# A transformer layer on eight cores: its two blocks of code made one, its feed-forward weights converted to bf16 in DRAM ahead of time, and another order of the work on every engine

## The chip, the cores and the metric

The kernel runs on the eight NeuronCores of one Trainium2 chip. The input is a batch of 4 sequences of 8192 tokens. A core takes one half (4096 tokens) of one sequence; no core talks to another. Each core has five engines that run programs of their own and meet in semaphores: PE (TensorE, matmuls), DVE (VectorE), ACT (ScalarE), POOL (GpSimd) and SP (which here only issues DMAs). The metric is the device time of the slowest core in microseconds (us).

## The reference, cut to what matters

```python
h = rmsnorm(x, norm_pre_mix)
aq, ak, av, mq, mk, mv, mo, mi, mf, gates = split(h @ w_in)        # 1024 -> 4360 columns
aq, ak = rope(aq), rope(ak)                                        # 8 query heads, 2 key/value heads of 64
attn_out = sliding_window_attention(aq, ak, av, sinks)             # window 128, blocks of 128
mq, mk = silu(causal_depthwise_conv(concat(mq, mk), conv_w, conv_b))
cell = mlstm_chunkwise(mq, mk, mv, mi + b_i, mf + b_f)             # 4 heads, chunks of 128, a state from chunk to chunk
mlstm_out = sigmoid(mo) * head_rmsnorm(cell)
merged = sigmoid(g_attn) * (attn_out @ w_attn_branch) + sigmoid(g_mlstm) * (mlstm_out @ w_mlstm_branch)
x = x + rmsnorm(merged @ w_out, norm_post_mix)
h2 = rmsnorm(x, norm_pre_ffn)
gate, up = split(h2 @ w_ffn_in)                                    # 1024 -> 2 x 2816
x = x + rmsnorm((silu(gate) * up) @ w_ffn_out, norm_post_ffn)
```

All inputs are float32. The kernel's matmuls read bf16, so every weight is converted on its way.

## The kernel before

The unit of work is a chunk g of 128 tokens; two chunks make a pair t of 256 tokens. A core first needs the mLSTM state at the start of its own half, so it works through three stages.

**The opening and the first half (steps s = -2 to 15).** For the 16 pairs of the other half (tensor `xp`) only keys, values and gates of the mLSTM are computed, and the state is carried along. Step s prepares pair t = s + 2 (normalise, transpose, project keys and gates, convolve) and finishes pair s (values, state). Steps 14 and 15 also begin the core's own first pair, number 16. The order on each engine is written out by hand: the functions `pe_mix`, `dve_mix`, `act_mix`, `pool_mix` and `sp_mix` each hold a loop over s with calls such as `proj_kvg` (key, value and gate projection), `proj_mqk` (the projections that `conv` convolves), `head` (multiply a chunk by its reciprocal norm into bf16), `turn_h` (transpose it on PE), `state_in`/`state`. Weights come into four float32 staging buffers (`stg`: `mergedT`, `prb`, `xr0`, `xr1`) in pieces of 512 KB and are converted: the first eight pieces (`first`: gates, mLSTM keys, mLSTM values, the last four of them for the values) by DVE in `load_first`, the other 44 (`later`) by POOL in `cast`, two in each step. The last eight of those, w_out's (`Wo`), are left for step 16: four `cast`s behind each of the two calls of `band`.

**The main stage (s = 16 to 33).** Step s does attention and mLSTM for pair s, the projections for pair s + 1, the gates and branch projections (`gates`, `branches`, `merge`, `merge_add`) for pair s - 1, and the output projection (`proj_out`, `square_o`, `rstd_o`, `scale_out`, `residual`) for pair s - 2. In each half of a step, PE's `turn_mo` needs `cell_out` on DVE, which needs `cell_scale` on POOL, which needs `cell_floor` on DVE, which needs `square_n` on ACT. PSUM's eight banks are handed out by `take`: banks 0 to 5 in a ring, 6 and 7 for `proj_out` and `cell_num`. Results are stored to `out` in DRAM.

**The feed-forward stage.** It is a second block of code, with a barrier of all engines between the two. It runs over 8 tiles of 512 tokens. A tile is, on PE, 22 column blocks of 128 (jb; 8 matmuls for gate, 8 for up: `g_use`, `u_use`), and then 8 output groups of 22 matmuls. Its weights fill the same SBUF space (`arena`) as all weights of the main stage. They come in 33 pieces of 512 KB of bf16 (22 of w_ffn_in, of which column blocks jb and jb + 1 need pieces jb and jb + 1; 11 of w_ffn_out) by DMAs that POOL issues and that convert from float32 on the way. Four of them (`EARLY`) are issued at the end of step 32, the others during tile 0, at most eight in flight.

## Time and profile before

| | us |
|---|---|
| median of 3 runs | 2222.1 (2219.03 to 2504.52) |
| the profiled execution | 2217.91 |
| its span on the slowest core (core 0) | 2216.4 |
| spans of all cores | 2207.2 to 2216.4 |
| mean granted clock of PE, share of full speed | 0.966 to 0.976 |

The span is the time from the first to the last instruction of a core; what lies around it is 1.5 us here. All readings below are of core 0. "Busy" is the time in which an engine executes; issuing a DMA, waiting on a semaphore and branching don't count. PE overlaps its matmuls, so a busy PE isn't always at its peak.

### The profile page before, as it was taken

How to read it: one execution, taken by the hardware profiler on the slowest of the kernel's cores; microseconds unless marked ns; L12 is line 12 of the kernel's file. 1: busy time of each engine (PE TensorE's matmuls, PEld its weight loads, DVE VectorE, ACT ScalarE, POOL GpSimd, SP SyncE). 2: the span in 40 equal slices, each digit the busy share in tenths (PEclk: the TensorE clock that was granted, in tenths of full speed). 3: DMA queues.
4: the chain of work that ended last, by engine and by line, in shares of the span. 5: the costliest groups of instructions: out<-in, count | busy, mean ns of one | idle time of the engine just before them, and what ended most of it. 6: DMA issues, size and time to landing. Idle time of an engine off the chain costs nothing. (4 is left out here: it accounts for less than half of the span.)

```text
span 2216.4 us, 45029 instructions; the slowest of 8 cores (2207.2 to 2216.4 us)
## 1 busy us (share of the span) xinstructions
PE 2025.3 (91%) x13801; PEld 1164.6 (53%) x13801; DVE 983.3 (44%) x2455; ACT 832.3 (38%) x1906; POOL 945.9 (43%) x1342
## 2 busy tenths in 40 slices
PE   2788759999999999999999696999999999999998
PEld 2555436666666666666666242444444444444443
DVE  4788656666666666666653120222212221212111
ACT  3777434555555555555543120222222221212111
POOL 3887685666666666666664321102020202020202
PEclk7999889999999999999999897999999999999999
DMA  7555231111111111110221996202020202020201
GB/s 212 168 167 170 79 100 41 61 59 60 60 60 52 59 60 60 60 60 2 89 77 39 167 152 109 96 11 104 1 105 11 104 10 105 10 96 20 75 2 58
DMA packets 77688, 168.03 MB, mean 76 GB/s; under 512 B 8208, under 2 KB 36368, under 8 KB 77328
## 3 DMA queue, kind: packets, MB, share of 16 engines
q1 hardware_dynamic: 51584, 147.85, 20.7%
q0 software_dynamic: 25872, 17.30, 6.1%
q8 instruction: 120, 1.97, 0.4%
q14 instruction: 112, 0.92, 0.1%
HBM read 148.87 MB, written 33.55 MB: 82 GB/s over the span
## 5 line engine op out<-in xcount | busy, mean ns | idle before, releaser
L325 PE MATMUL PS<-hT,arena 128*128 128x256 bf16 (+1 forms) x2816 | 347.3, 276 | 0.5 <-DVE arena L1043 0.5
L1861 PE MATMUL PS<-arena,f_actT 128*128 128x512 bf16 x1408 | 312.7, 384 | 19.6 <-DMA arena<-w_fo 19.4
L1925 DVE TENSOR_TENSOR f_actT<-f_sg,PS 128x512 bf16<-128x512 bf16 x176 | 120.8, 687 | 464.0 <-PE PS L1819 413.5
L1819 PE MATMUL PS<-hT,arena 128*128 128x512 bf16 x1408 | 310.2, 379 | 17.4 <-PEq L1652 9.3
L325 PE MATMUL PS<-arena,hT 128*128 128x512 bf16 (+2 forms) x1800 | 304.6, 311 | 19.4 <-ACT hT L807 16.2
L1819 PE MATMUL PS<-f_h2T,arena 128*128 128x512 bf16 x1408 | 306.5, 379 | 0.0
L325 PEld LDWEIGHTS PS<-hT,arena 128*128 128x128 bf16 x2816 | 274.7, 99 | 56.2 <-issue 4.7
L1889 ACT ACTIVATE f_sg<-PS 128x512 bf16<-128x512 f32 x176 | 104.3, 596 | 366.3 <-PE PS L1819 365.8
L1861 PEld LDWEIGHTS PS<-arena,f_actT 128*128 128x128 bf16 x1408 | 138.5, 98 | 192.5 <-issue 30.0
L1819 PEld LDWEIGHTS PS<-hT,arena 128*128 128x128 bf16 x1408 | 134.1, 96 | 185.9 <-issue 24.2
L1819 PEld LDWEIGHTS PS<-f_h2T,arena 128*128 128x128 bf16 x1408 | 137.3, 98 | 163.3
L325 PEld LDWEIGHTS PS<-arena,hT 128*128 128x128 bf16 x1800 | 145.8, 100 | 130.9 <-issue 37.5
L1936 DVE SCALAR_TENSOR_TENSOR f_r<-PS,f_yst,f_gains 128x512 f32<-128x512 f32 x64 | 45.1, 747 | 310.7 <-POOL f_yst L1788 310.7
L840 ACT ACTIVATE arena<-PS 128x512 bf16<-128x512 f32 x128 | 76.2, 595 | 240.6 <-PE PS L325 240.6
L1786 POOL TENSOR_TENSOR f_yst<-f_yst 128x1 f32<-128x1 f32 x32 | 6.2, 193 | 368.9 <-ACT f_h L1904 368.9
L1780 POOL TENSOR_SCALAR f_hst<-f_hst 128x1 f32<-128x1 f32 x28 | 5.3, 190 | 352.8 <-ACT f_h L1872 352.8
L1144 DVE SCALAR_TENSOR_TENSOR cacc<-PS,convw_s,cacc 128x256 f32<-128x256 f32 x288 | 139.3, 484 | 31.8 <-DVE cacc L1142 0.9
L1904 ACT ACTIVATE f_h<-PS 128x512 bf16<-128x512 f32 x64 | 38.2, 597 | 302.4 <-PE PS L1861 302.4
L1523 POOL TENSOR_TENSOR mergedT<-prb 128x256 bf16<-128x256 f32 x128 | 98.6, 770 | 84.6 <-DVE prb L1243 84.6
L325 PE MATMUL PS<-arena 128*128 128x256 bf16 x1024 | 133.6, 274 | 0.0
L325 PE MATMUL PS<-arena,mergedT 128*128 128x512 bf16 x512 | 118.7, 386 | 10.4 <-DVE rsq L1257 7.1
L1243 DVE SCALAR_TENSOR_TENSOR prb<-arena,PS 128x512 f32<-128x512 bf16 x128 | 87.6, 684 | 57.9 <-PE PS L325 32.0
(165 smaller groups left out, 2968.8 us busy)
## 6 DMA issues: line engine op xcount, KB each, us to landing
xb<-xp SPq DMA_DIRECT2D x32, 512.0 KB, 4.0
xb<-xm SPq DMA_DIRECT2D x32, 512.0 KB, 4.8
xr<-xm SPq DMA_DIRECT2D x32, 512.0 KB, 4.7
out<-xr SPq DMA_DIRECT2D x32, 512.0 KB, 4.3
f_xr<-out SPq DMA_DIRECT2D x32, 512.0 KB, 3.8
out<-f_xr SPq DMA_DIRECT2D x32, 512.0 KB, 2.6
f_xh<-out SPq DMA_DIRECT2D x28, 512.0 KB, 4.8
arena<-w_fi POOLq DMA_DIRECT2D x22, 512.0 KB, 28.9
```

The source lines that it names most:

```text
L325: ins = e.matmul(out_ap, lhsT=l, rhs=r, start=(i == 0), stop=(i == n - 1))
L840: e.activation(out=tg[i % 2][:], in_=P[:, 0:2 * T1], func=AF.Tanh, scale=0.5).then_inc(f, 1)
L1144: ins = STT(out=y, in0=P[:, 1 + j:1 + j + T1], scalar=convw[:, m, j:j + 1], in1=y, op0=ALU.mult, op1=ALU.add)
L1243: STT(out=pr[i % 2], in0=tg[i % 2][:], scalar=1.0, in1=P[:, :], op0=ALU.add, op1=ALU.mult).then_inc(f, 1)
L1523: TT(out=mergedT[:, ob, :], in0=pr[i % 2][:, 0:T1], in1=pr[i % 2][:, T1:2 * T1], op=ALU.add).then_inc(mg_done, 1)
L1786: after(e.tensor_tensor(out=s[:, 2:3], in0=s[:, 0:1], in1=s[:, 1:2], op=ALU.add))
L1819: ins = e.matmul(RING[u % NR], lhsT=l, rhs=r, start=(i == 0), stop=(i == n - 1))
L1861: ins = e.matmul(RING[u % NR], lhsT=actT[:, jb, c * 128:(c + 1) * 128], rhs=Wfo[:, jb, nh * 512:(nh + 1) * 512], start=(jb == 0), stop=(jb ...
L1889: e.activation(out=sg[jb % 2][:], in_=RING[u % NR], func=AF.Silu).then_inc(rfree[u % NR], 1)
L1904: e.activation(out=h2[:, nh * 512:(nh + 1) * 512], in_=RING[u % NR], func=AF.Square, accum_out=yst[:, g % 8, nh:nh + 1]).then_inc(yssq, 1)
L1925: e.tensor_tensor(out=actT[:, jb, :], in0=sg[jb % 2][:], in1=RING[u % NR], op=ALU.mult).then_inc(rfree[u % NR], 1)
L1936: e.scalar_tensor_tensor(out=r2[nh], in0=RING[u % NR], scalar=yst[:, g % 8, 3:4], in1=gains2[:, 1, nh * 512:(nh + 1) * 512], op0=ALU.mult, ...
```

## The change

1. The two blocks of code become one: each engine goes on from its part of the main stage to its part of the feed-forward stage without a barrier. PE's first feed-forward groups wait for the PSUM banks instead, and the last `proj_out` takes banks 4 and 5.
2. In steps 17 to 27 of the main stage POOL issues three DMAs in each (`convert`), DRAM to DRAM, which write the 33 pieces as bf16 into a tensor `w_bf`. SP loads them from there, without a conversion: six in step 33, as soon as the last gate and branch matmuls are done, the others in tile 0 between the loads of tokens.
3. w_out is no longer staged and cast: in step 16 POOL issues four DMAs that convert on the way (`load_o`).
4. 12 of the 15 constants are loaded from ACT's queue, and ACT's first two `square_x` no longer wait for the constants.
5. DVE casts only the first four pieces before its first step and the four pieces of the mLSTM values inside it. POOL's `cast`s: none in steps -2 and -1, two in steps 0 to 11, three in steps 12 to 15.
6. The order of calls is changed in the loops of PE, DVE, ACT and POOL.

The core of the diff:

```diff
+    w_bf = nc.dram_tensor("w_bf", [NJB + NJB // 2, 128, 2048], BF16, kind="Internal").ap()
...
-        EARLY = 4
+        EARLY = 6
...
-            dst, src = wpieces[i]
-            e.dma_start(out=dst, in_=src).then_inc(w2_in[i % NW], 16)
+            e.dma_start(out=wpieces[i][0], in_=half_copy(i)).then_inc(w2_in[i % NW], 16)
...
+            NCA = 3
...
-                k = min(left - 8, 2)
+                k = min(left, 0 if s < 0 else 3 if s >= 12 else 2)
...
-                        P, B, f = take(("out", g, nh), 6 + nh)
+                        P, B, f = take(("out", g, nh), (6 if g < NX - 1 else 4) + nh)
...
+                    if s == NT + 1:
+                        e.wait_ge(wb_out, 16 * NPC)
+                        for ob in (6, 7):
+                            for kind in ("X", "Y"):
+                                b, u = at[kind, NT - 1, ob]
+                                e.wait_ge(full[b], u + 1)
+                        for i in range(EARLY):
+                            load_w(e, i)
...
+                for dst, src in consts[NCA:]:
+                    e.dma_start(out=dst[:], in_=src).then_inc(const_in, 16)
+                square_x(0)
+                square_x(1)
                 e.wait_ge(const_in, ALL_CONST)
                 e.wait_ge(prep_p, 1)
                 e.wait_ge(prep_d, 1)
-                square_x(0)
-                square_x(1)
...
-                load_first()
+                load_first(0, NF1)
...
+                    if s == -2:
+                        load_first(NF1, NF)
...
+                def load_o(q):
+                    e.dma_start(out=Wo[:, 2 * q:2 * q + 2, :], in_=w_o_v[:, 2 * q:2 * q + 2, :]).then_inc(wo_in, 16)
...
+                def convert(i):
+                    if i < NPC:
+                        e.dma_start(out=half_copy(i), in_=wpieces[i][1]).then_inc(wb_out, 16)
...
-                    if s == NP:
-                        for j in range(load_at[s][0], load_at[s][0] + 4):
-                            cast(j)
...
+                    if NP < s < NT:
+                        convert(3 * (t - NP - 1))
                     if b:
                         cell_scale(2 * t)
...
-        TP_AT = [5, 10, 15, 20]
+        SQ_AT = [6, 10, 14, 18]
+        H2_AT = [7, 11, 15, 19]
+        TP_AT = [9, 13, 17, 21]
+        W_AT = [EARLY, 18, 23, NPC]
...
                             load_h(g0 + NS + c)
+                            if ti == 0 and c:
+                                for i in range(W_AT[c - 1], W_AT[c]):
+                                    load_w(e, i)
```

DVE in the opening, before (g counts the chunks; `mergedT`, `prb`, `xr0`, `xr1` are the staging buffers, x4 and x2 are repetitions, `gb0` is written by the first step's `kvg`, `cacc` by `conv`, and `arena<-xb2` is `head`):

```order
L1043 TENSOR_SCALAR arena<-xr0,gpre_s 128x256 x4
L1043 TENSOR_SCALAR arena<-xr1,gpre_s 128x256 x4
L1043 TENSOR_SCALAR arena<-mergedT,gpre_s 128x512 x2
L1043 TENSOR_SCALAR arena<-prb,gpre_s 128x512 x2
L1043 TENSOR_SCALAR arena<-xr0,gpre_s 128x512 x2
L1043 TENSOR_SCALAR arena<-xr1,gpre_s 128x512 x2
L1077 TENSOR_TENSOR gb0<-PS2,bif_s 128x8
L1077 TENSOR_TENSOR gb0<-PS3,bif_s 128x8
L1055 TENSOR_SCALAR arena<-xb2,xrs 128x1024
```

The same place in the changed kernel:

```order
L1059 TENSOR_SCALAR arena<-xr1,gpre_s 128x256 x4
L1093 TENSOR_TENSOR gb0<-PS2,bif_s 128x8
L1093 TENSOR_TENSOR gb0<-PS3,bif_s 128x8
L1158 TENSOR_SCALAR cacc0<-PS4,convw_s,convb_s 128x256
L1160 SCALAR_TENSOR_TENSOR cacc0<-PS4,convw_s,cacc0 128x256 x3
L1071 TENSOR_SCALAR arena<-xb2,xrs 128x1024
L1158 TENSOR_SCALAR cacc1<-PS5,convw_s,convb_s 128x256
L1160 SCALAR_TENSOR_TENSOR cacc1<-PS5,convw_s,cacc1 128x256 x3
L1117 TENSOR_TENSOR ab0<-PS0,gb0 128x8
L1118 COPY ab0<-PS0 128x8
L1071 TENSOR_SCALAR arena<-xb0,xrs 128x1024
L1059 TENSOR_SCALAR arena<-mergedT,gpre_s 128x512 x2
```

The four casts of 128x512 pieces that stood ahead of the first `kvg` now begin behind the step's second `head`.

POOL in step 16, first half, before (the two kinds of AFFINE_SELECT are `band`, `T2g` is written by `cell_scale`):

```order
L1482 AFFINE_SELECT arena<-arena 128x512
L1426 TENSOR_SCALAR arena<-mergedT 128x1024
L1426 TENSOR_SCALAR arena<-prb 128x1024
L1426 TENSOR_SCALAR arena<-xr0 128x1024
L1426 TENSOR_SCALAR arena<-xr1 128x1024
L1434 TENSOR_SCALAR xrs<-xst 128x1
L1435 TENSOR_TENSOR xrs<-xrs,nhalf 128x1
L1455 TENSOR_TENSOR qkr0<-rsk0 128x128
L1507 TENSOR_TENSOR nsc<-nsc,nhalf 128x4
L1513 TENSOR_SCALAR T2g<-tmo,nsc 128x128 x4
```

And in the changed kernel:

```order
L1504 AFFINE_SELECT arena<-arena 128x512
L1449 DMA arena<-w_o 128x2x1024 x2
L1456 TENSOR_SCALAR xrs<-xst 128x1
L1457 TENSOR_TENSOR xrs<-xrs,nhalf 128x1
L1477 TENSOR_TENSOR qkr0<-rsk0 128x128
L1533 TENSOR_TENSOR nsc<-nsc,nhalf 128x4
L1539 TENSOR_SCALAR T2g<-tmo,nsc 128x128 x4
```

Two DMA issues stand where four casts stood; the second half of the step changes in the same way.

SP at the end of the main stage, before (`out<-xr` are the last stores; then come the barrier and the feed-forward stage):

```order
L710 DMA out<-xr0 128x1024
L710 DMA out<-xr1 128x1024
L1652 UNCONDITIONAL_BRANCH
L1940 UNCONDITIONAL_BRANCH
L1738 DMA f_idb2<-idb 128x128
L1739 DMA f_gains2<-gains 128x2048
L1749 DMA f_xr0<-out 128x1024
```

And in the changed kernel:

```order
L166 DMA arena<-w_bf 128x8x256 x6
L716 DMA out<-xr0 128x1024
L716 DMA out<-xr1 128x1024
L1748 DMA f_idb2<-idb 128x128
L1749 DMA f_gains2<-gains 128x2048
L1759 DMA f_xr0<-out 128x1024
L1759 DMA f_xr1<-out 128x1024
L1754 DMA f_xh0<-out 128x1024
L1754 DMA f_xh1<-out 128x1024
L166 DMA arena<-w_bf 128x8x256 x12
```

Six weight loads moved ahead of the last two stores, the branches are gone, and the next twelve loads stand behind six other transfers.

## Rows read from the trace of the kernel before

**Rows 1.** Busy time by stretch (windows), core 0

```profile
core 0: us, PE busy (x) PEld busy (x) DVE busy (x) ACT busy (x) POOL busy (x), PEclk, DMA share, GB/s
0.00:60.00 60.00, 19.76 (x140) 14.40 (x140) 26.57 (x88) 19.57 (x33) 19.43 (x34) 0.74 0.76 211
60.00:223.00 163.00, 131.91 (x1164) 83.94 (x1164) 132.33 (x420) 122.89 (x234) 136.76 (x148) 0.95 0.56 166
275.00:333.00 58.00, 33.54 (x270) 19.59 (x268) 31.72 (x90) 21.31 (x59) 48.04 (x49) 0.79 0.30 95
333.00:1185.50 852.50, 827.95 (x7239) 574.33 (x7238) 547.94 (x1461) 424.84 (x1119) 531.38 (x806) 1.00 0.18 56
1243.70:1397.50 153.80, 126.08 (x559) 53.29 (x560) 24.13 (x32) 27.46 (x49) 37.07 (x52) 0.89 0.91 144
```

**Rows 2.** DVE's timeline in the opening: start us, length us, instruction, idle before

```profile
12.06 0.17 DVE L1264 TENSOR_SCALAR convw_s<-convw_s 128x16 f32<-128x16 f32 x1 [10.52 <-DMA pair_s<-pair]
...
19.62 2.19 DVE L1043 TENSOR_SCALAR arena<-xr,gpre_s 128x256 bf16<-128x256 f32 x8
...
33.60 0.88 DVE L1043 TENSOR_SCALAR arena<-xr,gpre_s 128x512 bf16<-128x512 f32 x2 [2.53 <-DMA xr<-w_in]
...
48.83 0.26 DVE L1077 TENSOR_TENSOR gb<-PS,bif_s 128x8 f32<-128x8 f32 x2
```

**Rows 3.** First half: PE's timeline (two `turn_h`) and one POOL cast

```profile
70.27 0.62 PE L338 MATMUL PS<-idb_s,arena 128*128 128x128 bf16 x8
...
209.08 0.62 PE L338 MATMUL PS<-idb_s,arena 128*128 128x128 bf16 x8
...
137.55 3.23 POOL L1422 TENSOR_SCALAR arena<-mergedT,gpre_s 128x512 bf16<-128x512 f32 x2
```

**Rows 4.** DVE's waits, 70 to 222 us: total us, times, longest

```profile
DVE arena L1055 <- POOL xrs L1435: 5.2, 10, 1.0
```

**Rows 5.** Timelines of PE, POOL and DVE, steps 14 and 16

```profile
247.18 0.58 PE L362 MATMUL PS<-idb_s,qkr 128*128 128x128 bf16 x4 [3.08 <-POOL qkr L1461]
...
304.37 0.59 PE L438 MATMUL PS<-idb_s,mo_out 128*128 128x128 bf16 x4 [11.28 <-DVE mo_out L1232]
...
330.81 0.58 PE L438 MATMUL PS<-idb_s,mo_out 128*128 128x128 bf16 x4 [9.33 <-DVE mo_out L1232]
...
292.25 5.49 POOL L1426 TENSOR_SCALAR arena<-xr 128x1024 bf16<-128x1024 f32 x2
...
329.80 0.75 DVE L1232 TENSOR_TENSOR mo_out<-T2g,PS 128x256 bf16<-128x256 bf16 x2 [4.11 <-POOL T2g L1513]
```

**Rows 6.** PE's waits, 335 to 1185 us

```profile
PE PS L438 <- DVE mo_out L1232: 14.4, 15, 2.7
```

**Rows 7.** POOL's timeline in step 25

```profile
871.83 1.03 POOL L1507 TENSOR_TENSOR nsc<-nsc,nhalf 128x4 f32<-128x4 f32 x1 [2.88 <-DVE nsc L1222]
```

**Rows 8.** PE's timeline, the last output projections and tile 0

```profile
1221.05 3.61 PE L325 MATMUL PS<-arena,mergedT 128*128 128x512 bf16 x16 [1.98 <-POOL mergedT L1523]
1228.12 6.31 PE L325 MATMUL PS<-arena,mergedT 128*128 128x512 bf16 x16 [3.46 <-DVE rsq L1257]
1243.69 15.73 PE L1819 MATMUL PS<-hT,arena 128*128 128x512 bf16 x64 [9.26 <-PEq L1652]
...
1397.73 2.54 PE L1819 MATMUL PS<-f_h2T,arena 128*128 128x512 bf16 x11
```

**Rows 9.** The chain of waits: starts of tiles 2 and 3

```profile
1514.87 20.72 PE PS L1819 x96
...
1630.61 20.72 PE PS L1819 x96
```

**Rows 10.** DMA queues, 1176 to 1400 us, and 22 to 30 us

```profile
q0 software_dynamic: 25872, 17.30, 60.7%
...
DMA packets 1026, 2.12 MB, mean 266 GB/s; under 512 B 62, under 2 KB 62, under 8 KB 1026
```

**Rows 11.** POOL's timeline: four DMA issues of converting loads

```profile
1220.74 3.81 POOL L157 DMA_DIRECT2D arena<-w_fi  x4
```

287 lines of the change are left out of this document (141 added, 146 removed).

## The prediction

> **What bounds the kernel now.** Read the busy times by stretch first [rows 1]. From 333 to 1185 us PE is busy 828.0 of 852.5 us at full clock: this stretch can lose at most 24.5 us. Behind tile 0 PE works without a gap: tile 2 starts at 1514.87 and tile 3 at 1630.61, so a tile takes 115.7 us [rows 9], and nothing in the change touches that. What is left are four stretches where PE isn't the bound: the opening (19.8 us of PE work in 60), the first half (60 to 223: PE, DVE and POOL all near 81 to 84% busy), step 16 (275 to 333: PE 33.5 of 58 while POOL is at 48.0), and tile 0 (153.8 us for a tile of 115.7, DMA share 0.91, clock down to 0.89). Between the last two groups of matmuls and tile 0 there is also a hole of 9.26 us in front of the feed-forward block [rows 8]. So the argument goes place by place, and since each of these places lies on the path of every later one, the gains add.
>
> **The last output projections, the barrier and tile 0.** Before, the last `proj_out` starts at 1228.12 after waiting 3.46 us for banks 6 and 7, and its 16 matmuls take 6.31 us instead of 3.61 since PE's clock has fallen [rows 8]. It gets banks 4 and 5 now, so it follows its predecessor (1221.05 + 3.5 = 1224.5) and ends at about 1228.1. The feed-forward stage may start there if pieces 0 and 1 are in: SP issues six loads at about 1219 (the last `branches`, 2 us ahead of the row at 1221.05), and at 266 GB/s, which the queue of plain loads reached in the opening [rows 10], 512 KB take 2.0 us, so all six are in by 1233 and the first two by 1226. Start 1228.1 instead of 1243.69: **-15.6 us**. Then tile 0. The converting DMAs moved 17.30 MB in 60.7% of 224 us, 136 us or 4.1 us a piece [rows 10]; PE wants two pieces in every 6.9 us (two column blocks), and the last piece comes long after PE wants it. As plain bf16 loads a piece takes 2.0 us, under the 3.45 that PE leaves. What stays exposed is the start of the second batch: SP passes the last store first. Before, 9.26 us passed from the end of the last `proj_out` to tile 0, most of it for that store [rows 8]; so SP goes on at about 1228.1 + 9.3 = 1237, issues six transfers of together 3.0 MB (11.5 us at 266 GB/s) and then piece 6, which lands at about 1251, piece 7 at 1253. PE reaches column block 6 at 1228.1 + 6 x 3.45 = 1248.8 and waits for both until 1253: 4 us. Then the loads run ahead. Tile 0 takes 115.7 + 4 instead of 1397.73 - 1243.69 = 154.0: **-34.5**. Together -50; bounds -54 (no wait) and 0 (a piece still costs 4.1 us, see the rivals). The loads are nearer to the plain rows, as they leave from the same queue.
>
> **Step 16.** PE stands 11.28 and 9.33 us before the two `turn_mo` [rows 5]. In the first half POOL's four casts (two take 5.49) lie between `band` and `cell_scale`; they go, 11.0 us for two DMA issues of 0.95 (3.81 for four [rows 11]). What is late next: ACT's `square_n` and the chain behind it, some 3.5 us after PE is through. In the second half DVE had waited 4.11 us for POOL [rows 5]; only that goes, since before `cell_out` DVE still has its conversions and convolutions to do. 11.3 - 3.5 + 4.1 = 11.9, and about 1 us from matmuls that no longer run at half clock after the holes: **-13** (bounds -9 and -19).
>
> **The opening.** The 8 casts for the mLSTM keys end at 21.8; the first `kvg` follows the values' casts at 34.4, which had waited for pieces to trickle in [rows 2]. Now it follows at once; the four casts (0.88 each) come back inside the step: -12.6 + 3.5 = -9.1. The constants were in at 12.06, with SP's 15 issues in a row; spread over two queues, and with ACT's squares ahead of that wait, `head` starts about 4 us earlier. And the two first steps lose their four POOL casts of 3.2 us [rows 3], behind which `rstd_x` and so DVE's `head` wait; 14.4 us for the first step (34.4 to 48.83) has room for 4 of that. Sum **-17** (bounds -10: only the casts' move; -21). DMA bandwidth, at 0.76 of the engines' share [rows 1], is the cover that this needs: the four value pieces must land by about 27 us.
>
> **The first half.** A step takes (209.08 - 70.27)/11 = 12.6 us [rows 3]. Of that DVE idles about 1 us; 5.2 us over the stretch is `head` waiting for POOL [rows 4], and `head` now stands behind a convolution. I take 0.3 us a step: **-4** (bounds -9 and +3, since reordering an engine at 81% may also add a wait). Steps 12 to 15 have three casts: POOL, busy 136.8 of 163 us, gets 3.2 us more in each. Steps 12 and 13 grow by about 2, step 15 by 1, step 14 is long enough: **+5** (bounds 0 and +8). In step 14 `turn_qk` no longer follows its projection directly, and 3.08 us of PE's wait [rows 5] can go: **-3** (0 to -4).
>
> **The main stage.** PE waits 14.4 us in 15 waits before `turn_mo` [rows 6], of 24.5 us that it is idle in all. `cell_floor` now stands ahead of `head` on DVE (0.74 us), and the output gate's projection comes earlier. That brings `cell_out` just in time: **-12** (bounds -16 and +8). The additions: three DMA issues of 0.95 us a step on POOL for eleven steps. The first stands ahead of `cell_scale`, where POOL has idled 2.88 us [rows 7]: covered. The second delays `merge_add` and, three calls on, `diagonal` by about 1 us, which still comes as PE gets there; without that cover it would cost up to 1 us x 11. The DRAM-to-DRAM traffic, three pieces of 4.1 us of the engines in 57 us, adds 0.2 to a share of 0.18 [rows 1]; x loads have a step of slack. SP's new wait for the conversions is met five steps before; behind it stand only the last two stores.
>
> The Trainium skill, page "DMA: Bandwidth & Descriptors", section "SWDGE vs HWDGE vs iDMA", says that GpSimd writes the descriptors of its DMAs into SBUF state from which VectorE locks it out in its two-port mode. In the trace before, the four issues stand beside an almost idle DVE [rows 11], so no row here shows it; by that rule the three issues would stretch while DVE is 64% busy, and with double their length the sum would lose up to 11 us.
>
> **The sum.** -50 - 13 - 17 - 4 + 5 - 3 - 12 = -94. On the profiled execution 2217.9 - 94 = 2123.9; the median of the runs, 2222.1, lies 4.2 above it: **2128 us**.
>
> **The rivals.**
> (a) The new order only moves waits: main stage, first half and step 14 give nothing, and the opening gives 10. 2128 + 12 + 4 + 3 + 7 = 2154. For it: in the first half three engines are over 80% busy, and an order written by hand can trade one wait for another. Against it: the one wait that repeats in the main stage is named, and what delays it moves. A stretched issue on POOL ends here as well. 0.20.
> (b) The reload isn't hidden: narrow rows (512 bytes) cost the plain loads what they cost the converting ones, 4.1 us. 27 pieces from 1251 on end at 1360, where they end now; tile 0's start is earlier, its end isn't. 2128 + 50 = 2178. Against it: opening loads with rows of 2 and 4 KB at 266 GB/s; for it: none of them had rows of 512 bytes. 0.08.
> (c) Slower than before: a DRAM-to-DRAM DMA holds POOL until much of it has moved. Its places are the three `convert`s of a step: two stand ahead of a `cell_scale`, where up to 2.9 us are covered [rows 7] and PE waits one for one beyond, one ahead of `merge_add` and `diagonal` without cover. An issue that holds POOL for D costs (D - 2.9) + D + (D - 2.9) in a step; 94 us are eaten from D = 4.8, which is little more than the 4.1 that a piece takes to move, and with two pieces' time, 8.2 us, the sum is 11 x 18.8 = 207: 2335. Against it: four issues in 3.81 us [rows 11], with the transfers themselves far from done. 0.03.
> (d) More than forecast: opening -21, main stage -16, first half -9, step 16 -19. 2128 - 19 = 2109, and with the reload never waited for 2105. 0.09.
>
> **How the numbers follow.** The forecast has 0.60. Its own range is 2112 to 2145; (a) reaches to 2165, (d) to 2104. The range 2104 to 2165 leaves out (b), (c) and the edges, under 2 in 10. About 2% is what a measurement of this kernel tells from no change: 2177.7. Faster by more: the forecast, (a), (d) and half of (b), 0.93; the same 0.04; slower 0.03.
>
> **What the profile of the changed kernel would show.** The second step's `kvg` at 30 to 33 us on DVE; steps of 12.3 us in the first half, two of 14 near its end; under 9 us of PE's wait before the two `turn_mo` of step 16; main steps of 56.4 us instead of 57.4; the first feed-forward matmul directly behind the last output projection; tile 0 of 118 to 122 us with one wait near its column block 6; POOL issues of about 1 us. I would be wrong if the steps of the main stage got longer, if issues on POOL took several us, or if tile 0 still waited in its second half.

## The result, and the profile after

The changed kernel is faster: ratio to before 0.9764, 95% interval 0.9736 to 0.9792. The runs compared took 2167.5, 2167.8 and 2169.3 us, some 53 us less than the kernel before; 2128 was forecast, with a range of 2104 to 2165. Some executions, the profiled one among them, had one half of the chip's cores at a lower granted clock and took 2376 us or more, so the readings are from core 5, which is of the other half; its span is 2171.3 us.

First the busy times by stretch, which answer to [rows 1]: opening, steps 1 to 11, step 16, steps 17 to 31, tile 0. PEclk is PE's granted clock as a share of full speed; a stretch at 0.5 runs at half of it.

```profile
core 5: us, PE busy (x) PEld busy (x) DVE busy (x) ACT busy (x) POOL busy (x), PEclk, DMA share, GB/s
0.00:62.84 62.84, 28.46 (x207) 19.37 (x207) 32.45 (x108) 27.88 (x48) 14.68 (x36) 0.99 0.67 193
62.84:216.10 153.26, 122.70 (x991) 77.76 (x991) 113.42 (x363) 106.61 (x198) 121.49 (x129) 0.88 0.53 152
283.84:333.53 49.69, 33.20 (x272) 19.39 (x269) 31.31 (x94) 20.47 (x56) 33.42 (x43) 0.87 0.40 79
333.53:1180.33 846.80, 830.01 (x7247) 574.53 (x7246) 550.58 (x1461) 422.79 (x1122) 572.41 (x841) 1.00 0.35 77
1222.76:1344.94 122.18, 118.83 (x562) 53.41 (x561) 26.11 (x36) 28.15 (x51) 19.13 (x31) 0.97 0.63 191
```

The second row is the surprise: eleven steps take 153.3 us. The same steps before, on core 0, in the same columns:

```profile
70.27:209.08 138.81, 111.78 (x991) 71.19 (x991) 113.47 (x364) 104.87 (x198) 118.42 (x129) 0.95 0.58 168
```

DVE's work is the same, 113.4 us, and fills 74% of the time instead of 82%. PE has the same 991 instructions and is busy 10.9 us longer with them, at a granted clock of 0.88 instead of 0.95; it is idle 30.6 us instead of 27.0. So of the 14.5 us that the steps grew by, most is matmuls that take longer, and 3.5 is idle time of PE. The clock isn't all of it, though. Two steps at the full clock, the first of the changed kernel and the second of before, take 12.94 and 12.31 us:

```profile
159.52:172.46 12.94, 9.86 (x92) 6.34 (x91) 10.26 (x34) 9.76 (x18) 10.99 (x12) 1.00 0.57 170
```

```profile
120.10:132.41 12.31, 9.62 (x91) 6.23 (x90) 10.59 (x34) 9.54 (x18) 10.64 (x13) 1.00 0.62 172
```

PE's timeline (start, length, instruction, idle before) shows the borders: the first transpose of all, the first ones of steps 1 and 12, and the waits in steps 15 and 16.

```profile
20.30 1.01 PE L347 MATMUL PS<-idb_s,arena 128*128 128x128 bf16 x8 [20.30 <-DVE arena L1071]
...
62.84 1.03 PE L347 MATMUL PS<-idb_s,arena 128*128 128x128 bf16 x8
...
216.10 0.62 PE L347 MATMUL PS<-idb_s,arena 128*128 128x128 bf16 x8
...
272.15 0.58 PE L371 MATMUL PS<-idb_s,qkr 128*128 128x128 bf16 x4 [6.89 <-POOL qkr L1483]
...
292.38 0.59 PE L479 MATMUL PS<-diag,onesb_s 128*128 128x512 bf16 x2 [2.13 <-POOL diag L1494]
...
310.35 0.59 PE L447 MATMUL PS<-idb_s,mo_out 128*128 128x128 bf16 x4 [5.91 <-DVE mo_out L1248]
...
332.19 0.59 PE L447 MATMUL PS<-idb_s,mo_out 128*128 128x128 bf16 x4 [3.66 <-DVE mo_out L1248]
```

A step is (216.10 - 62.84)/11 = 13.93 us, where it was 12.62. Before `turn_mo` of step 16, PE waits 5.91 and 3.66 us instead of 11.28 and 9.33 [rows 5]; the wait of 2.13 us for POOL's `diag` is new.

From the same landmarks in both traces (first transpose of a step on PE), core 0 before and core 5 after, the difference falls into six places:

| place | before, us | after, us | difference | forecast |
|---|---|---|---|---|
| opening, to step 1 | 70.3 | 62.8 | -7.4 | -17 |
| steps 1 to 11 | 138.8 | 153.3 | +14.5 | -4 |
| steps 12 to 15 | 65.2 | 67.7 | +2.6 | +5 - 3 |
| step 16 | 57.9 | 49.7 | -8.2 | -13 |
| steps 17 to 31 | 853.3 | 846.8 | -6.5 | -12 |
| steps 32, 33 and tile 0 | 212.2 | 164.5 | -47.8 | -50 |
| sum | | | -53 | -94 |

That this sum meets the 53 us of the runs is in part luck, for cores differ by some us. Behind tile 0, where nothing was changed, core 5 took 826.5 us in the profiled execution and core 0 before 818.6, so core 5's span fell by 45.1 us only. With means over the eight cores before and cores 4 to 7 after, the six differences are -5.5, +15.3, +4.8, -8.1, -6.1 and -46.4 us.

The opening. On ACT's own queue the issues of the last constants are slow, and DVE's work begins when the last one is in, at 17.73 us instead of 12.06 [rows 2]. ACT's timeline:

```profile
1.05 0.41 ACTq L917 DMA_DIRECT2D bif_s<-bif  x1
...
5.63 2.34 ACTq L917 DMA_DIRECT2D onesb_s<-onesb  x1
8.00 1.60 ACTq L917 DMA_DIRECT2D sel_s<-sel  x1
9.63 1.05 ACTq L917 DMA_DIRECT2D pair_s<-pair  x1
```

DVE's, and below it the place of the second row before:

```profile
17.73 0.17 DVE L1280 TENSOR_SCALAR convw_s<-convw_s 128x16 f32<-128x16 f32 x1 [16.19 <-DMA pair_s<-pair]
...
24.50 0.23 DVE L1093 TENSOR_TENSOR gb<-PS,bif_s 128x8 f32<-128x8 f32 x2
```

```profile
34.40 0.23 DVE L1077 TENSOR_TENSOR gb<-PS,bif_s 128x8 f32<-128x8 f32 x2
```

The first `kvg` stands at 24.50 where it stood at 34.40, so the moved casts did what was said; the late constants took away a part of it (consts_sp, below, shows how much).

The waits in steps 1 to 11 (62.8 to 216 us; total us, times, longest):

```profile
DVE cacc L1158 <- PE PS L334: 12.9, 10, 3.4
PE PS L415 <- POOL arena L1471: 9.1, 8, 1.8
...
DVE ab L1117 <- PE PS L385: 8.4, 9, 1.5
...
PE PS L392 <- DVE ab L1118: 6.6, 11, 0.6
PE PS L398 <- DVE Rm L1143: 5.7, 7, 1.1
```

DVE waits for PE's last convolved projection (`cacc`) and for its `cumsum` (`ab`), PE waits for DVE in `spread` (L398, from `Rm`) and in `turn_ab` (L392), and for POOL's `weigh_v` (L415). Before, DVE waited 1.0 us for projections over the same steps and not at all for `cumsum`. But one wait of PE's was longer before: 12.4 us over these steps in front of `turn_ab`, where it is 6.6 now:

```profile
PE PS L383 <- DVE ab L1102: 12.4, 11, 1.8
```

The main stage, PE's waits from 333.5 to 1180 us; the row answers to [rows 6], 14.4 us there:

```profile
PE PS L447 <- DVE mo_out L1248: 7.2, 15, 2.8
```

Half of the wait before `turn_mo` is left, some 0.25 us in most steps where it was 0.81; in the last one it is 2.8 us and was 2.7.

The conversions' issues on POOL, by group (count, busy us, mean ns):

```profile
L1526 POOL DMA_DIRECT2D w_bf<-w_fi x19 | 17.1, 903 | 0.4 <-issue 0.4
```

The end of the main stage and tile 0, PE's timeline, for [rows 8]; between the second and third row PE works on, apart from the wait shown:

```profile
1217.79 5.13 PE L334 MATMUL PS<-arena,mergedT 128*128 128x512 bf16 x23
1222.76 20.88 PE L1826 MATMUL PS<-hT,arena 128*128 128x512 bf16 x96
1246.99 16.73 PE L1826 MATMUL PS<-hT,arena 128*128 128x512 bf16 x64 [3.35 <-DMA arena<-w_bf]
...
1344.78 2.54 PE L1826 MATMUL PS<-f_h2T,arena 128*128 128x512 bf16 x11
```

The feed-forward stage starts where the last `proj_out` ends, waits once, 3.35 us before column block 6, and finishes tile 0 in 122 us. SP's timeline behind it: six loads, the last two stores, and then twelve loads that take 27.11 us to issue.

```profile
1213.96 7.97 SPq L166 DMA_DIRECT2D arena<-w_bf  x6
1225.48 5.23 SPq L716 DMA_DIRECT2D out<-xr  x2
...
1236.24 27.11 SPq L166 DMA_DIRECT2D arena<-w_bf  x12
```

### The profile page after: what moved, and what is told of

Its sections match the earlier page's. It is cut to its first block, busy times and chain, and to the rows that moved or that the text cites. A ratio compares the mean times of both kernels' runs of the same rounds, so it can differ in the third digit from the quotient of the medians.

```text
span 2374.7 us, 45042 instructions; the slowest of 8 cores (2164.2 to 2374.7 us)
## 1 busy us (share of the span) xinstructions
PE 2244.9 (95%) x13801; PEld 1227.7 (52%) x13801; DVE 984.8 (41%) x2455; ACT 834.0 (35%) x1906; POOL 944.3 (40%) x1338
## 4 chain that ended last, share of the span: by engine, by line
PE 84%; DVE 6%; issue 4%; POOL 2%; ACT 1%; DMA 1%; DVEq 0%; ACTq 0%; POOLq 0%; SPq 0%
PE PS L1826 31%; PE PS L334 28%; PE PS L1872 16%; DVE cacc L1160 2%; PE PS L479 1%; PE PS L392 1%; PE PS L469 1%; PE PS L347 1%; PE PS L483 1%; PE PS L1838 1%; PE PS L492 1%; DVE arena L1168 1%; DVE cacc L1158 1%; DMA xr<-w_in 1%; POOL nsc L1533 0%
## 5 line engine op out<-in xcount | busy, mean ns | idle before, releaser
L1826 PE MATMUL PS<-f_h2T,arena 128*128 128x512 bf16 x1408 | 371.9, 437 | 0.0
L1826 PE MATMUL PS<-hT,arena 128*128 128x512 bf16 x1408 | 371.5, 436 | 0.0
L1872 PE MATMUL PS<-arena,f_actT 128*128 128x512 bf16 x1408 | 371.1, 437 | 0.0
L334 PE MATMUL PS<-hT,arena 128*128 128x256 bf16 (+1 forms) x2816 | 358.5, 280 | 0.5 <-DVE arena L1059 0.5
L334 PE MATMUL PS<-arena,hT 128*128 128x512 bf16 (+2 forms) x1800 | 310.8, 315 | 14.2 <-ACT hT L820 13.5
L334 PEld LDWEIGHTS PS<-hT,arena 128*128 128x128 bf16 x2816 | 279.0, 101 | 59.7 <-issue 8.9
L1872 PEld LDWEIGHTS PS<-arena,f_actT 128*128 128x128 bf16 x1408 | 152.8, 109 | 214.4 <-issue 214.4
L1826 PEld LDWEIGHTS PS<-f_h2T,arena 128*128 128x128 bf16 x1408 | 152.7, 109 | 213.8 <-issue 213.8
L1826 PEld LDWEIGHTS PS<-hT,arena 128*128 128x128 bf16 x1408 | 152.4, 109 | 212.2 <-issue 209.8
L1947 DVE SCALAR_TENSOR_TENSOR f_r<-PS,f_yst,f_gains 128x512 f32<-128x512 f32 x64 | 45.1, 747 | 352.8 <-POOL f_yst L1801 352.8
L1549 POOL TENSOR_TENSOR mergedT<-prb 128x256 bf16<-128x256 f32 x128 | 92.2, 724 | 84.1 <-DVE prb L1259 83.9
```

The costliest lines, as they stand in the source:

```text
L334: ins = e.matmul(out_ap, lhsT=l, rhs=r, start=(i == 0), stop=(i == n - 1))
L1549: TT(out=mergedT[:, ob, :], in0=pr[i % 2][:, 0:T1], in1=pr[i % 2][:, T1:2 * T1], op=ALU.add).then_inc(mg_done, 1)
L1826: ins = e.matmul(RING[u % NR], lhsT=l, rhs=r, start=(i == 0), stop=(i == n - 1))
L1872: ins = e.matmul(RING[u % NR], lhsT=actT[:, jb, c * 128:(c + 1) * 128], rhs=Wfo[:, jb, nh * 512:(nh + 1) * 512], start=(jb == 0), stop=(jb ...
L1947: e.scalar_tensor_tensor(out=r2[nh], in0=RING[u % NR], scalar=yst[:, g % 8, 3:4], in1=gains2[:, 1, nh * 512:(nh + 1) * 512], op0=ALU.mult, ...
```

## The experiments

Ratios are to the kernel before, with their 95% interval. Three quantities recur. "A step" is a mean over steps 1 to 11. "The main stage" runs from the second transpose of step 17 to the first of step 32: 848.7 us before, 841.8 in the changed kernel. "The first-half order" is the order of calls of steps -2 to 15.

### Is it the order of calls in the first half?

**half_old.** The loops over s of steps -2 to 15 as in the kernel before, on PE, ACT, DVE and POOL; casts, constants and all later steps as changed. On PE:

```diff
                     if s > 0:
                         state_in(2 * s - 1)
+                    if b:
+                        turn_mk(2 * s + 1)
                     if a:
                         proj_kvg(2 * t)
-                    if b:
-                        turn_mk(2 * s + 1)
-                    if a:
                         proj_kvg(2 * t + 1)
                     if main:
                         proj_tok("q", 2 * t, C_AQ)
+                        turn_qk(2 * t)
                         proj_mqk(t, 0)
                         proj_tok("q", 2 * t + 1, C_AQ)
...
                     if a:
                         proj_mqk(t, 2)
+                    if b:
+                        proj_tok("MV", 2 * s, C_MV)
+                    if a:
+                        proj_mqk(t, 3)
                     if 0 <= s + 1:
                         spread(s + 1)
-                    if main:
-                        turn_qk(2 * t)
-                    if b:
-                        proj_tok("MV", 2 * s, C_MV)
-                    if a:
-                        proj_mqk(t, 3)
+                    if a:
+                        cumsum(t)
                     if b:
                         proj_tok("MV", 2 * s + 1, C_MV)
                         state_in(2 * s)
                     if a:
-                        cumsum(t)
                         turn_ab(t)
                     if s == NP - 1:
```

> The changed kernel with the four loops of steps -2 to 15 (PE, ACT, DVE, POOL) in the order of calls of before; all else as changed. Theory (order): the steps of the first half take 14 us instead of 12.9 because of the new order of calls, so they go back to 12.6 to 13.0 us and the time falls by 13 to 18 us against the changed kernel, a ratio to before of about 0.969. Rival (casts and clock): POOL's casts of 3.5 us in place of 3.2, three of them from step 12 on, and PE's lower granted clock make the steps long whatever the order; then steps stay at 14 us and the ratio stays at 0.976.

Measured: 2157.1 us, 0.9726 (0.9709 to 0.9744), 10 us less than the changed kernel. PE's timeline, steps 1 and 12, core 1:

```profile
62.72 0.45 PE L347 MATMUL PS<-idb_s,arena 128*128 128x128 bf16 x5
...
202.84 0.62 PE L347 MATMUL PS<-idb_s,arena 128*128 128x128 bf16 x8
```

A step is 12.74 us, with the same two casts in each, and its start at 62.7 is that of the changed kernel. The waits in these steps:

```profile
PE PS L392 <- DVE ab L1117: 11.4, 11, 1.5
...
PE PS L415 <- POOL arena L1469: 2.5, 5, 1.4
...
DVE cacc L1157 <- PE PS L334: 1.5, 4, 0.5
```

DVE hardly waits for PE. The order of calls is the cause: the casts of these steps are the same, and the steps are short again. The clock is no rival of its own, since it came back with the order, but it carries a part of the loss. PE is busy 113.14 us here at a clock of 0.94, with the 991 instructions that took 122.70 us at 0.88 in the changed kernel; the second figure of this row is PE's:

```profile
62.72:202.84 140.12, 113.14 (x991) 71.53 (x990) 113.94 (x364) 105.04 (x198) 118.92 (x130) 0.94 0.59 167
```

Over its eight cores steps 1 to 11 take 140.2 us as a mean. In consts_sp (below), which has the changed kernel's order there, they take 151.0. So the order costs 10.8 us in these steps, and the runs gain 10. The changed kernel's profiled execution, from which the 14.5 us of the table come, was some 2 to 3 us longer in these steps (153.3 on core 5, mean of cores 4 to 7 154.2).

**only_pe, only_dve.** One engine's loop alone in its old order.

The edit on PE is the one above; on DVE, among others:

```diff
                     if a:
                         kvg(2 * t + 1)
+                    if nx:
+                        head(2 * nx)
...
                     if s + 1 >= 0:
                         log_w(s + 1)
-                    if nx:
-                        head(2 * nx)
```

> The changed kernel with PE's first-half loop alone in its old order. Theory (PE's new order is what makes a step long): steps of 12.7 us, time as with all four put back, ratio 0.9726. Rival (ACT's, DVE's or POOL's order does it, or it takes several): steps stay at 13.5 to 14 us, ratio 0.976.

> The changed kernel with DVE's first-half loop alone in its old order (head ahead of the convolutions again). Theory (DVE, the engine that every step goes through several times, sets it): steps of 12.7 us, ratio 0.9726. Rival (PE's order does it): steps stay at 13.5 to 14 us, ratio 0.976.

Measured: PE alone 2164.4 us, 0.9755 (0.9740 to 0.9769), a step of 12.96 us; steps 14 and 15 take 43.0 us (core 3) instead of 37.8, which hides part of the gain in the total. DVE alone 2171.9 us, 0.9788 (0.9768 to 0.9807), a step of 13.85 us. So it is PE's order, and the step came near its forecast of 12.7 us while the ratio of 0.9726 was missed. That steps 14 and 15 get longer with it wasn't forecast.

**cumsum_early, spread_late, mk_early.** One call of PE's loop moved back, the rest as changed; the three edits stand one behind the other, in this order.

```diff
                     if a:
                         proj_mqk(t, 3)
+                    if a:
+                        cumsum(t)
                     if b:
                         proj_tok("MV", 2 * s + 1, C_MV)
                         state_in(2 * s)
                     if a:
-                        cumsum(t)
                         turn_ab(t)
                     if s == NP - 1:
...
                     if a:
                         proj_mqk(t, 2)
+                    if main:
+                        turn_qk(2 * t)
+                    if b:
+                        proj_tok("MV", 2 * s, C_MV)
+                    if a:
+                        proj_mqk(t, 3)
                     if 0 <= s + 1:
                         spread(s + 1)
-                    if main:
-                        turn_qk(2 * t)
-                    if b:
-                        proj_tok("MV", 2 * s, C_MV)
-                    if a:
-                        proj_mqk(t, 3)
                     if b:
                         proj_tok("MV", 2 * s + 1, C_MV)
...
                     if s > 0:
                         state_in(2 * s - 1)
+                    if b:
+                        turn_mk(2 * s + 1)
                     if a:
                         proj_kvg(2 * t)
-                    if b:
-                        turn_mk(2 * s + 1)
-                    if a:
                         proj_kvg(2 * t + 1)
                     if main:
```

> The changed kernel with one call moved back in PE's first-half loop: cumsum stands ahead of the second half's value projection again, not directly ahead of turn_ab. Theory (order, and this call the main part of it): DVE's alpha no longer waits 0.7 us and PE's turn_ab no longer 0.6 us in each step; 8 to 12 us of the 16 come back, ratio 0.971. Rival (another call of the new order, or several together): PE then waits at the next place instead, 0 to 4 us.

> The changed kernel with one call moved in PE's first-half loop: spread stands behind the value projection and the last convolved projection again. With PE's whole old order the steps 1 to 12 took 12.95 us instead of 13.85. Theory (spread too early: PE waits 0.7 to 1.1 us for DVE's Rm in front of it): steps of 13.0 to 13.3 us. Rival (it is the pair kvg and turn_mk, or only all moves together): 13.8 us as before.

> The changed kernel with one call moved in PE's first-half loop: turn_mk of the second chunk stands ahead of both kvg projections again. Theory (turn_mk behind kvg delays state_in and with it the step): steps of 13.0 to 13.3 us. Rival (spread's place does it): 13.8 us.

Measured: cumsum_early 2168.0 us, 0.9769 (0.9756 to 0.9783), a step of 13.82; spread_late 0.9749 (0.9733 to 0.9766), runs of 2163.7 to 2165.6 us, a step of 13.67 on core 0 and 13.77 on core 1; mk_early 0.9799 (0.975 to 0.9849), a step of 13.75 (core 1, like cumsum_early's). None does it alone, and none reached its forecast of 13.0 to 13.3 us a step, or of 8 to 12 us in the time. With `cumsum` early, `spread` waits for DVE 10.8 us instead of 5.7: a wait was handed on. Steps 14 and 15 take 40.8 us (core 1), longer than the 37.8 of the changed kernel, as in only_pe; why wasn't followed further.

**back_old.** The two moves of cumsum_early and spread_late together.

```diff
                     if a:
                         proj_mqk(t, 2)
+                    if main:
+                        turn_qk(2 * t)
+                    if b:
+                        proj_tok("MV", 2 * s, C_MV)
+                    if a:
+                        proj_mqk(t, 3)
                     if 0 <= s + 1:
                         spread(s + 1)
-                    if main:
-                        turn_qk(2 * t)
-                    if b:
-                        proj_tok("MV", 2 * s, C_MV)
-                    if a:
-                        proj_mqk(t, 3)
+                    if a:
+                        cumsum(t)
                     if b:
                         proj_tok("MV", 2 * s + 1, C_MV)
                         state_in(2 * s)
                     if a:
-                        cumsum(t)
                         turn_ab(t)
                     if s == NP - 1:
```

> The changed kernel with the back half of PE's first-half loop in its old order: spread behind the last convolved projection and cumsum ahead of the second value projection. Each of these moved alone left a step at 13.6 to 13.8 us; PE's whole old order gave 12.95. Theory (the two belong together: spread's wait for DVE and turn_ab's wait for DVE each need the value projection as cover, and moving one back only hands the wait to the other): 12.9 to 13.1 us a step in steps 1 to 12. Rival (turn_mk between the kvg projections is needed for it as well): 13.5 us or more.

Measured: 2160.2 us, 0.9734 (0.9721 to 0.9747). PE's timeline, core 1:

```profile
66.66 0.61 PE L347 MATMUL PS<-idb_s,arena 128*128 128x128 bf16 x4
...
208.99 0.62 PE L347 MATMUL PS<-idb_s,arena 128*128 128x128 bf16 x8
```

A step is 12.94 us (13.2 on core 5), where PE's whole order gave 12.96. So `spread` and `cumsum` together are what makes the step long, as the theory said. Its reason, cover, is argued from the code: in a step work goes to and fro between PE and DVE. PE's `spread` needs DVE's running maximum, DVE's last `conv` needs a projection of PE that stands behind `spread`, DVE's `alpha` needs `cumsum`, and `turn_ab` needs `alpha`. In the old order a value projection lies in front of `spread` and another between `cumsum` and `turn_ab`. The new order puts the first behind `spread` and the second ahead of `cumsum`, so those crossings have nothing beside them, and moving one call back leaves the other bare.

The trace bears this out for DVE, whose wait before `cacc` is 0.7 us where it was 12.9. It doesn't for PE, core 1:

```profile
66.66:208.99 142.33, 110.57 (x991) 71.23 (x991) 110.10 (x359) 107.95 (x198) 120.00 (x129) 0.97 0.55 163
```

PE is idle 31.8 us over these steps, no less than the 30.6 of the changed kernel, with 13.8 of them before `weigh_v`, for POOL. What came back is the time of its matmuls: 110.57 us at a clock of 0.97 for 122.70 at 0.88. Why the new order has more stretches at half the clock, with hardly more idle time, was not tried, and how much of the loss hangs on it alone stays open.

### The opening and the casts

**consts_sp.** All 15 constants from SP again; ACT's squares stay ahead of its wait.

```diff
-            NCA = 3
+            NCA = 15
```

> The changed kernel with all 15 constants issued by SP again, ACT's first two squares still ahead of the wait for them. Theory (ACT's queue is late): DVE's first work comes at 12 us instead of 17.7 and the first transpose on PE at 15 to 16 us instead of 20.3, 4 us off the time (ratio 0.9745). Rival (the opening is bound by the weight pieces, which then leave SP 7 us later): the first transpose comes earlier, but the step at 34.1 us does not, and the time is the same or up to 3 us longer.

Measured: 2164.5 us, 0.9777 (0.9735 to 0.9819). Four runs took 2163.1 to 2164.6 us and one 2188.5, so the gain of some 4 us in the total, which the theory forecast, is not shown by the ratio; the trace shows the gain in the opening. DVE's timeline, core 0, and below it PE's:

```profile
12.28 0.17 DVE L1280 TENSOR_SCALAR convw_s<-convw_s 128x16 f32<-128x16 f32 x1 [10.74 <-DMA pair_s<-pair]
```

```profile
14.86 1.01 PE L347 MATMUL PS<-idb_s,arena 128*128 128x128 bf16 x8 [14.86 <-DVE arena L1071]
...
57.37 0.62 PE L347 MATMUL PS<-idb_s,arena 128*128 128x128 bf16 x8
```

The first transpose comes 5.4 us earlier and step 1 begins at 57.4, not 62.8, so nothing was given back at the value pieces. Against 70.27 before [rows 3] that is -12.9, inside the forecast's bounds. Core 0 is the kindest pair to compare, however: as means over all eight cores step 1 begins at 58.6 us here and at 68.8 before, which is -10.2, at the bound of -10. Two views of DMA issues (size, median us from issue to landing) go with it, in the changed kernel and then with SP issuing:

```profile
pair_s<-pair ACTq DMA_DIRECT2D x1, 1.0 KB, 8.0
```

```profile
pair_s<-pair SPq DMA_DIRECT2D x1, 1.0 KB, 3.0
```

One kilobyte takes 8.0 us when ACT issues it at 9.63; SP, rid of the twelve constants, had by 9.3 sent two weight pieces of 512 KB and a chunk of x. When SP issues it at 9.17 these come behind it, and it takes 3.0. The queue of ACT isn't slow as such: its first constant, `bif_s`, landed after 3.9 us, and after 3.7 from SP. The large transfers fit both, but queue and traffic were not changed one at a time.

**combo.** half_old and consts_sp together, and the reload of pieces 6 and 7 ahead of the last stores (PE had waited 6.76 us for them in half_old).

```diff
+                        for nh in range(2):
+                            b, u = at["out", NX - 1, nh]
+                            e.wait_ge(full[b], u + 1)
+                        load_w(e, EARLY)
+                        load_w(e, EARLY + 1)
                     if s >= NP + 2:
                         store(2 * s - 4)
```

> The kernel with the first half in its old order, with two more edits: all constants from SP, and SP loads the feed-forward pieces 6 and 7 as soon as the last output projection's matmuls are done, ahead of the last two stores. Theory (each of the three losses stands at a place of its own, so the repairs add): 2157 less 5 us for the constants (first transpose at 14.9 instead of 20 us) and less 6 us for PE's wait of 6.76 us before column block 6, 2146 us, ratio 0.967. Rival (the opening's start is given back at the value pieces, and the wait for piece 6 moves to piece 8): 2155 us, ratio 0.972.

Measured: 2146.5 us, 0.9668 (0.9653 to 0.9682). The repairs add, and this version beats both kernels. PE's one wait for a piece in tile 0 is now before column block 8; on core 1 it is 3.16 us, on the other cores between nothing and 2.1:

```profile
1234.35 1.01 PE L1828 MATMUL PS<-hT,arena 128*128 128x512 bf16 x2 [3.16 <-DMA arena<-w_bf]
```

**early12.** combo, with pieces 8 to 11 directly behind the stores.

```diff
             def sp_ffn(e):
+                for i in range(EARLY + 2, EARLY + 6):
+                    load_w(e, i)
```

> The kernel with the first half in its old order, constants from SP and pieces 6 and 7 early (2146.5 us), and pieces 8 to 11 loaded directly behind the last stores, ahead of the feed-forward stage's own constants and tokens. PE's wait of 3.16 us before column block 8 is for piece 8, whose load leaves behind six other DMAs. Theory: the wait goes, 2143.5 us, ratio 0.9655. Rival: the pieces land no earlier since the last stores hold SP, 2146.5 us.

Measured: 2146.7 us, 0.9683 (0.9654 to 0.9711), no change. The wait for the piece is gone, but PE's timeline has another in its place, since the tokens of tile 1 now come behind the pieces. Neither theory had this. The view is of core 6; on the others that wait is 1.0 to 2.9 us.

```profile
1243.16 1.01 PE L1842 MATMUL PS<-f_idb,f_h 128*128 128x128 bf16 x8 [4.44 <-DVE f_h L1930]
```

**casts_even.** combo, with POOL's casts spread over steps -1 to 15.

```diff
-                k = min(left, 0 if s < 0 else 3 if s >= 12 else 2)
+                k = min(left, 0 if s < -1 else 3 if s in (4, 8) else 2)
```

> The kernel with the first half in its old order, constants from SP and pieces 6 and 7 early (2146.5 us), but POOL casts two pieces in nearly every step from -1 to 15 (three in steps 4 and 8), instead of none before step 0 and three in steps 12 to 15. If the third casts cost what was forecast (5 us in steps 12 to 15), this is 3 to 5 us faster, 2142 us; if the casts in step -1 cost the opening as much, it is the same, 2146 us.

Measured: 2146.7 us, 0.9669 (0.9656 to 0.9683): no change in the total, but not for the reason given. On core 1 steps 12 to 15 take 61.4 us instead of 68.2 in combo, 7 us less (5.0 as a mean of all cores), and step 16 2.2 us less; the steps behind the third casts of steps 4 and 8 take 15.8 and 15.4 us instead of 12.4 and 13.2. A third cast cost 2 to 3.5 us in these places too; step -1's casts cost nothing (step 1 at 56.8 and 56.7).

### The main stage and step 16

**all_old.** half_old with steps 16 to 33 in the old order too; conversions, w_out by DMA and one block stay.

On POOL, for the second conversion (other calls of all four engines are put back likewise):

```diff
+                    if NP < s < NT:
+                        convert(3 * (t - NP - 1) + 1)
                     if c:
                         merge_add(v, 0)
```

> The changed kernel with the loops of all steps, -2 to 33, in the order of calls of before on PE, ACT, DVE and POOL; what is left of the change is the opening, w_out by DMA, the conversions ahead of time and one block. If the new order of the main stage is worth the 6.5 us that its length fell by, this is 6 to 7 us slower than the kernel with only the first half's order put back (ratio 0.972); if the main stage's gain comes from elsewhere (fewer disturbances), the two are equal (0.969).

Measured: 0.9749 (0.9734 to 0.9763), runs of 2161.4 to 2165.6 us. The main stage takes 853.8 us: 12.1 more than in half_old, and 5.1 more than before. The forecast had 6 to 7. PE's waits in it, core 1:

```profile
PE PS L447 <- DVE mo_out L1251: 14.5, 15, 2.7
PE PS L479 <- DVE prb L1262: 6.3, 11, 0.8
```

The first row is that of before [rows 6]. The second is new: eleven waits, as many as there are steps with conversions, and neither before nor the new order has it. So the 12.1 us are two things: the wait before `turn_mo` (14.5 here, 7.2 in the changed kernel), and a wait that the conversions make in the old order and not in the new.

**conv_moved.** all_old, with the second conversion of a step issued next to the third.

```diff
-                    if NP < s < NT:
-                        convert(3 * (t - NP - 1) + 1)
...
                     if NP < s < NT:
+                        convert(3 * (t - NP - 1) + 1)
                         convert(3 * (t - NP - 1) + 2)
```

> The kernel with all loops in their old order, but the second conversion of each step issued right ahead of the third instead of ahead of merge_add. There the main stage (steps 17 to 31) took 853.8 us, with a wait of PE's for DVE's prb of 0.6 us in 11 steps that neither the kernel before nor the new order has. Theory (that conversion's 0.9 us stands uncovered in POOL's way to merge_add): 848 us. Rival (the traffic costs it, wherever it is issued): 854 us.

Measured: 0.9734 (0.9716 to 0.9752), the main stage 848.8 us, and the wait for `prb` is gone from the list; `mo_out` still stands at 14.5. It was the issue ahead of `merge_add`, not the traffic. And 848.8 is before's 848.7: where their issues are covered, the conversions cost nothing. The new order is then worth 848.8 less 841.7, 7 us.

**double_conv.** half_old, with each conversion issued a second time into a tensor nobody reads.

```diff
                         e.dma_start(out=half_copy(i), in_=wpieces[i][1]).then_inc(wb_out, 16)
+                        e.dma_start(out=w_b2[i].rearrange("p (a b) -> p a b", a=wpieces[i][2]), in_=wpieces[i][1]).then_inc(wb_out, 16)
```

> The kernel with the first half in its old order, but every conversion is issued twice, the second time into another tensor in DRAM that nobody reads: six DMA issues on POOL a step instead of three and twice the traffic. Theory (the main stage kept 5 us less than its new order gave because of the conversions): the 15 main steps get another 5 us or more longer, 841.7 to 847 us or above. Rival (the conversions are free, the 5 us come from elsewhere): 842 us again.

Measured: 2193.9 us, 0.9895 (0.9878 to 0.9912), 37 us more than half_old; the main stage 880.7 instead of 841.7. Since the issues were doubled together with the traffic, it doesn't say which of them costs, and conv_moved answers its question better. An issue is as short as before, with two exceptions in POOL's timeline:

```profile
482.57 0.83 POOL L1526 DMA_DIRECT2D w_b<-w_fi  x1 [15.91 <-issue]
...
842.25 0.68 POOL L1525 DMA_DIRECT2D w_bf<-w_fo  x1 [9.61 <-issue]
```

and PE's:

```profile
485.24 3.57 PE L335 MATMUL PS<-hT,arena 128*128 128x256 bf16 x16 [16.60 <-DVE prb L1259]
```

The queue of POOL's DMAs (packets, MB, share of 16 engines) carries 44.4% from 400 to 965 us:

```profile
q0 software_dynamic: 44278, 29.11, 44.4%
```

With three conversions a step that share was 23.0%, and POOL was never held. So what the forecast's rival (c) feared exists at twice this rate: the first hold alone cost PE 16.60 us.

**s16_old.** combo, with step 16 alone in its old order.

```diff
+                for s in range(NP, NP + 1):
...
-                for s in range(NP, NT + 2):
+                for s in range(NP + 1, NT + 2):
```

> The kernel with the first half in its old order, constants from SP and pieces 6 and 7 early (2146.5 us), with step 16 alone in the old order of calls as well. From its start to the next step's, step 16 took 57.9 us before, 49.7 in the changed kernel and 47.3 with all loops in old order. Theory (the new order of the main stage costs step 16 2.4 us, where nothing of a step before covers it): 2144 us. Rival (the step after pays it back): 2146.5 us.

Measured: 0.9682 (0.9652 to 0.9712), runs of 2140.9, 2142.1, 2145.3 and 2159.0 us. On core 1 step 16 takes 47.5 us instead of 49.3 (47.4 to 48.2 on the eight cores, against 49.3 to 50.3). Its two `turn_mo` waits are 4.7 and 5.1 us, in sum 9.8 where the new order has 9.6, so the gain isn't there. Nor is it the wait for `diag`: half_old's step 16 takes 49.8 us on core 1 and has a single one, of 0.4 us. PE's wait in `spread` for DVE's `Rm` is 1.5 us in the new order and 0.3 here; the rest of the 2 us wasn't followed. The interval of the ratio holds both theories: that the total gains is not shown.

## Why the prediction was wrong

The sum said -94, the kernel gave -53, and the time of 2167.5 lies 2.5 us above the range. Of the 41 us that are missing, the first half has 18, the opening 10, the main stage 6 and step 16 5. Step by step:

**The first half** (-4, bounds -9 and +3) is the step that failed as a mechanism. The prediction read DVE's 5.2 us of waits for POOL [rows 4], took them as shortened, and booked the gain; it named "reordering an engine at 81%" as a risk of 3 us. It also took DVE to idle about 1 us a step, where 113.47 us of work in 138.81 leave 2.3. It didn't look at PE's waits in these steps, nor follow what the moved PE calls had stood beside. The steps grew by 14.5 us, 10.8 of them by the order (consts_sp against half_old), against a ceiling of 3. half_old and only_pe show that it is PE's order, back_old that it is `spread` and `cumsum`, and that only both together undo it. A part of it is a granted clock of 0.88 instead of 0.95, which the sum had no term for. Rival (a), the new order only moves waits, came nearest at 2154, but it stopped at a gain of nothing, where the sign had turned.

**The opening** (-17, bounds -10 and -21) gave -7.4 (-5.5 by the means). The failing step is the one of the constants, "spread over two queues", by which "`head` starts about 4 us earlier": PE's first transpose came 2.8 us later. With the constants back on SP it comes 2.7 us earlier than before, and the opening gives -12.9 on core 0, -10.2 as a mean. So the constants are about half of what was missed. The move of the casts held; that the two first steps' free POOL is worth another 4 us isn't shown.

**The main stage** (-12, bounds -16 and +8) gave -6.5 by the table, and the term that was mis-sized is "That brings `cell_out` just in time": of 14.4 us of waits before `turn_mo` 7.2 are left. The other half of the account was right: the conversions' issues are covered in the new order, and conv_moved shows that they cost nothing where they are; all_old shows what the second issue costs without that cover, 5.1 us, under the "up to 1 us x 11" of the text. That half_old and all_old lie 12.1 us apart is no support for the -12; it is 7 of order and 5 of uncovered issues.

**Step 16** (-13) gave -8.2, less than its bound of -9. The two waits before `turn_mo` shrank from 20.6 to 9.6 us, 11.0 for a forecast 11.9 (5.91 us of the first left where 3.5 were reckoned, 3.66 of the second where 5.2). What was missed is the rest of the step: PE isn't busy for less (33.4 before, 33.2 after), so the 1 us from faster matmuls didn't come, and the new order of the main stage, never weighed for step 16, costs some 2 us there (s16_old, and 47.4 us in all_old).

**Steps 12 to 15** (+5 for the third casts, -3 for `turn_qk`) gave +2.6, the forecast's +2 by chance: the cores of before lie between 61.3 and 65.2 us, and by the means it is +4.8. casts_even prices the third casts at 5 to 7 us, and on core 5 PE waits 6.89 us in step 15 for a `qkr` that POOL's `add_q` writes, where 3.08 were to go.

**The tail, the barrier and tile 0** (forecast -50) held: -47.8. The feed-forward stage starts directly behind the last `proj_out`; the wait was 3.35 us for a forecast 4, at the column block named. In half_old, which has the same tail, this wait lies between 2.2 and 6.9 us on its eight cores, so that the size came out is in part luck. The loads took SP 27.11/12 = 2.3 us each to issue, little under the 3.45 that PE leaves, and stood behind stores and tokens. combo and early12 show both sides of that queue.

**The length of an issue.** POOL's issues of `w_fi` took 903 ns beside a DVE that is busy 550.6 of 846.8 us, as against 3.81/4 = 0.95 us beside an almost idle one [rows 11]. The Trainium skill, page "DMA: Bandwidth & Descriptors", section "SWDGE vs HWDGE vs iDMA", has GpSimd's descriptor writing locked out by VectorE's two-port mode. The trace shows no stretching of the issues; whether DVE was in that mode no row shows. The 11 us that hung on it were kept out of the sum, and they didn't come.

## What to carry to other kernels

Where two engines hand work to and fro several times in a step, ask of every moved call what it covered, not only what it waited for; list both directions of the waits, and price the uncovered crossing by the number of steps. Split a longer step into PE's idle and busy time and look at the granted clock before calling all of it waiting. When two versions differ by just what was forecast, look whether it is the forecast's wait that went: the 12 us between two orders of the main stage were two things. A second queue doesn't by itself make small transfers early: look which large ones are now sent ahead of them. When single moves all fail to undo a loss, undo them in pairs before you call the order innocent.

## What the runs showed of the hardware

The same 991 instructions of PE took 111.8, 122.7, 113.1 and 110.6 us at granted clocks of 0.95, 0.88, 0.94 and 0.97 (before, changed, half_old, back_old). A 1 KB constant landed 8.0 us after its issue behind weight pieces, and 3.0 us ahead of them. ACT's own DMA issues, 0.41 us at first, took up to 2.34 us in that stretch, and SP's issue of 512 KB of x at 5.62 us took 3.65; why wasn't tried. POOL's queue took six converting DRAM-to-DRAM pieces a step with issues of 0.9 us, until a single issue held the engine for 15.91 us. Plain loads of 512 KB in rows of 512 bytes took SP 2.3 us each to issue when twelve followed each other; at the start the first two pieces with rows of 1 KB took 0.53 us each. Whether the rows or the length of the queue make the difference isn't shown, as the x load of 3.65 us has rows of 4 KB.
